# First-quarter products over tokens 0 to 511 placed between two halves of the x loads, in an eight-core decoder layer

### Which function is being tuned?

```python
mod = cond @ w_mod[l] + b_mod[l]                 # cond = silu(c), a vector of 1024
shift, scale, gate = jnp.split(mod, 3, -1)
hn = _rmsnorm(h, norm_g[l]) * (1.0 + scale[:, None, :]) + shift[:, None, :]
u = hn @ w_in[l]                                 # 1024 x 1024 by 1024 x IN_WIDTH
...                                              # four token mixers, gates, merge
h = h + gate[:, None, :] * (merged @ w_out[l])
return _rmsnorm(h, final_g)
```

### Which lines change?

- x tiles 0 to 3 are loaded first, then the first quarter's weights and `w_mod` slabs; x tiles 4 to 7 are loaded behind these, ahead of the second quarter.
- The products of k 0 and 1 over tokens 0 to 511 (n = 0) are made first, while x tiles 4 to 7 are loaded, normalised and transposed through banks 4 to 6. Then come k 0 and 1 over tokens 512 to 1023, and the order of before.
- TensorE multiplies slabs 6 and 7 of quarter 0 and slabs 0 to 3 of quarter 1; VectorE sums the others. Before, TensorE had slabs 0 to 2 of quarter 0.
- The modulation moves to the last 16 columns of bank 7, and the eighth product accumulates in the other 496 columns of that bank in the quarters; its last 16 columns for k 0 to 5 are made at the start of quarter 3, in 18 narrow matmuls. `last_bank` is gone.
- ScalarE calls Sqrt once ahead of the first square; it makes the high part of the first quarter's weights, which VectorE made before. VectorE makes the first three float32 tiles instead of one.
- TensorE's idle stretches are filled with other counts of dummy matmuls (`warm`, `keep_clock`).

```diff
@@ -63,9 +63,13 @@
         CV: 24, CV + 1: 25, BI: 18, BI + 1: 19}
 FIRST = 4
 QUARTERS = 4
-ON_PE = 3
-HN_ORDER = [(n, k) for k in range(KT) for n in range(2)]
+EARLY_X = 4
+ON_PE = ((6, 7), (0, 1, 2, 3), (), ())
+HN_ORDER = [(0, 0), (0, 1), (1, 0), (1, 1)] + [(n, k) for k in range(2, KT) for n in range(2)]
+HN_F32_BY_VECTOR = (0, 1, 2)
 MOD_BANK = 7
+MOD_AT = HALF - 4 * QUARTERS
+MOD_COLS = slice(MOD_AT, HALF)
 OWN_AT = {AG: 0, BQ: 2, BG: 4, CQ: 6, CG: 7, DG: 9}
@@ -86,6 +90,19 @@
         def sem(name):
             return ctx.enter_context(nc.semaphore(name))
...
+        def x_bank(i, h):
+            if i < EARLY_X:
+                return 2 * ((i + 1) % 3) + h
+            return 4 + (2 * (i - EARLY_X) + h) % 3
         counts = {}
@@ -459,16 +476,23 @@
         @block.sync
         def _(sp):
             sp.dma_start(par[:, :], ins["params"]).then_inc(s_params_landed, 16)
...
+            def load_x(i):
                 sp.dma_start(slot(XT + i), x_d[0, i * P:(i + 1) * P, :]).then_inc(s_x_landed[i], 16)
+            for i in range(EARLY_X):
+                load_x(i)
             for q in range(QUARTERS):
+                if q == 1:
+                    for i in range(EARLY_X, NT):
+                        load_x(i)
                 src = w_in_d[0, q * 2 * P:(q + 1) * 2 * P, AK * P:(AK + FIRST) * P].rearrange("(k p) c -> p k c", p=P)
                 sp.dma_start(w4_raw[q], src).then_inc(s_w_landed[q % 2], 16)
                 for k in range(KT):
...
                     src = w_mod_d[0, k * P:(k + 1) * P, 0:2 * D].rearrange("p (g c) -> p g c", g=2)
                     sp.dma_start(w_mod[k].rearrange("p (g c) -> p g c", g=2),
                                  src[:, :, q * 2 * P:(q + 1) * 2 * P]).then_inc(s_w_mod_landed[k], 16)
@@ -613,90 +637,124 @@
             def turn_x(i):
                 pe.wait_ge(s_xn_ready, i + 1)
                 for h in range(2):
...
                     for k4 in range(4):
                         k = 4 * h + k4
...
+                        last = pe.transpose(bank[x_bank(i, h)][:, k4 * P:(k4 + 1) * P],
                                             slot(XT + i)[:, k * P:(k + 1) * P], ident)
                     last.then_inc(s_xn_turned, 1)
...
+            def mod_column(q, o):
+                at = MOD_AT + 4 * q + o
+                return bank[MOD_BANK][:, at:at + 1]
+            def slab_modulation(q, k):
+                pe.wait_ge(s_w_mod_landed[k], 16 * (q + 1))
                 for o in range(4):
...
+                    last = mm(mod_column(q, o), w_mod[k][:, o * P:(o + 1) * P], cond[:, k:k + 1],
+                              start=False, stop=(q == 0 and k == ON_PE[0][-1]), skip_group_check=True)
                 last.then_inc(s_mod_read, 1)
...
+            def summed_modulation(q):
+                pe.wait_ge(s_mod_acc, summed(q))
                 for o in range(4):
...
+                    last = mm(mod_column(q, o), acc[q][:, o * P:(o + 1) * P], ones_column,
+                              start=(q == 0 and o == 0), stop=(q > 0), skip_group_check=True)
+                if q:
+                    last.then_inc(s_mod_done, 1)
+            def product(b, k, w, h, at=None, start=False, stop=False):
+                q, c, first = k // 2, b % 4 * P, b // 4 * HALF
+                if at is None:
+                    at = slice(0, MOD_AT if b == MOD_BANK and k < KT - 2 else HALF)
+                return mm(bank[b][:, at], w[q][:, k % 2, c:c + P], h[:, k, first + at.start:first + at.stop],
+                          start=start, stop=stop, skip_group_check=(b == MOD_BANK))
             def first_products(z):
                 n, k = HN_ORDER[z]
...
-                banks = range(4) if n == 0 else range(4, MOD_BANK)
...
+                q = k // 2
+                seam = z % 4 == 3 and q + 1 < QUARTERS
+                banks = range(4) if n == 0 else range(4, MOD_BANK if seam else MOD_BANK + 1)
                 pe.wait_ge(s_hn_hi_ready, z + 1)
                 for b in banks:
...
+                    product(b, k, w4_hi, hn_hi, start=(k == 0 and b != MOD_BANK))
                 pe.wait_ge(s_w4_lo_ready, q + 1)
                 for b in banks:
...
+                    product(b, k, w4_lo, hn_hi)
                 pe.wait_ge(s_hn_lo_ready, z + 1)
                 for b in banks:
...
+                    last = product(b, k, w4_hi, hn_lo, stop=(k == KT - 1))
                     if k == KT - 1:
                         last.then_inc(s_proj_done, 1)
...
+                if seam:
+                    pe.wait_ge(s_gains_ready, q + 2)
+                    product(MOD_BANK, k, w4_hi, hn_hi)
+                    product(MOD_BANK, k, w4_lo, hn_hi)
+                    product(MOD_BANK, k, w4_hi, hn_lo)
+                if z == 4 * (QUARTERS - 1):
+                    for k in range(KT - 2):
+                        product(MOD_BANK, k, w4_hi, hn_hi, at=MOD_COLS)
+                        product(MOD_BANK, k, w4_lo, hn_hi, at=MOD_COLS)
+                        product(MOD_BANK, k, w4_hi, hn_lo, at=MOD_COLS)
+            def keep_clock(count):
                 for _ in range(count):
...
+                    mm(bank[MOD_BANK][:, 0:P], ident, lru_w[:, 0, :], start=False, stop=False, skip_group_check=True)
+            def warm(count):
+                for _ in range(count):
+                    mm(bank[6][:, P:2 * P], ident, ident, start=True, stop=True)
             pe.wait_ge(s_ident_landed, 16)
             warm(20)
             pe.wait_ge(s_cond_ready, 1)
...
+            for i in range(EARLY_X):
                 turn_x(i)
...
                 warm(3)
...
+            for k in range(1, KT - len(ON_PE[0])):
+                pe.wait_ge(s_mod_acc, k)
+                warm(3)
+            summed_modulation(0)
+            for k in ON_PE[0]:
+                slab_modulation(0, k)
             warm(3)
...
+            pe.wait_ge(s_low_k_turned, EARLY_X)
+            pe.wait_ge(s_high_k_turned, EARLY_X)
+            pe.wait_ge(s_w4_hi_ready, 1)
+            first_products(0)
+            first_products(1)
+            pe.wait_ge(s_lru_w_zero, 1)
+            for i in range(EARLY_X, NT):
+                turn_x(i)
+                if i - EARLY_X < len(ON_PE[1]):
+                    slab_modulation(1, ON_PE[1][i - EARLY_X])
+                keep_clock(2)
             pe.wait_ge(s_low_k_turned, NT)
...
+            pe.wait_ge(s_high_k_turned, NT)
+            first_products(2)
+            pe.wait_ge(s_mod_acc, summed(1) - 1)
+            keep_clock(3)
+            summed_modulation(1)
+            first_products(3)
+            for q in range(1, QUARTERS):
                 pe.wait_ge(s_w4_hi_ready, q + 1)
                 for z in range(4 * q, 4 * q + 4):
...
                     if z % 4 == 3 and q + 1 < QUARTERS:
...
+                        summed_modulation(q + 1)
                     first_products(z)
...
-            last_bank()
             pe.wait_ge(s_tables_landed, TAB_DMAS)
             pe.wait_ge(s_lru_w_landed, 128)
             project((4, 5, 6))
@@ -1257,6 +1315,10 @@
             nc.scalar.activation(cond, pcs("c"), ACT.Silu).then_inc(s_cond_ready, 1)
             after(s_cond_ready)
+            def first_w_high(q):
+                act.wait_ge(s_w_landed[q % 2], 16 * (q // 2 + 1))
+                nc.scalar.activation(w4_hi[q], w4_raw[q], ACT.Copy).then_inc(s_w4_hi_ready, 1)
             def square_of_x(i):
                 act.wait_ge(s_x_landed[i], 16)
                 nc.scalar.activation(scratch, slot(XT + i), ACT.Square, accum_out=ssq[:, i:i + 1])\
@@ -1272,28 +1334,25 @@
             def low_k_turned(i):
                 act.wait_ge(s_xn_turned, 2 * i + 1)
                 nc.scalar.activation(x_turned[:, 0:4, i * P:(i + 1) * P],
...
+                                     bank[x_bank(i, 0)][:, :].rearrange("p (k t) -> p k t", t=P), ACT.Copy)\
                     .then_inc(s_low_k_turned, 1)
+            nc.scalar.activation(rs2, pc("eps"), ACT.Sqrt)
             square_of_x(0)
             square_of_x(1)
             root_of_two(0)
...
+            square_of_x(2)
+            low_k_turned(0)
+            square_of_x(3)
+            root_of_two(2)
+            low_k_turned(1)
+            first_w_high(0)
+            low_k_turned(2)
+            low_k_turned(3)
             def hn_high(z):
                 n, k = HN_ORDER[z]
...
+                if z not in HN_F32_BY_VECTOR:
                     if z >= 4:
                         act.wait_ge(s_hn_lo_ready, z - 3)
                     nc.scalar.activation(hn_f32[z % 4], x_turned[:, k, halves(n)], ACT.Identity, scale=gs[:, k:k + 1],
@@ -1311,8 +1370,25 @@
                 nc.scalar.activation(slot(PROJ[ct])[:, halves(n)], bank[q][:, :], ACT.Copy).then_inc(s_evac, 1)
                 act.wait_ge(s_evac, after(s_evac))
+            act.wait_ge(s_gains_ready, 1)
+            act.wait_ge(s_low_k_turned, EARLY_X)
+            hn_high(0)
+            hn_high(1)
+            square_of_x(4)
+            square_of_x(5)
```

(135 more changed lines are left out.)

36 lines of the change are left out of this document (removed).

### What did one profiled run look like?

How to read it: one execution, slowest core, us unless ns; L and a number is a source line. 1 busy time by engine, 2 the same in 40 slices (tenths; PEclk the granted TensorE clock), 3 DMA queues, 4 the chain that set the end, 5 groups by cost and what they waited for, 6 DMA issues and landing times.

```text
span 459.5 us, 11956 instructions; the slowest of 8 cores (452.6 to 459.5 us)
## 1 busy us (share of the span) xinstructions
PE 429.9 (94%) x5230; PEld 302.2 (66%) x5230; DVE 301.5 (66%) x606; ACT 162.5 (35%) x286; POOL 59.5 (13%) x46
## 2 busy tenths in 40 slices
PE   6889899999999999989999999999999999969884
PEld 6777787888577579988945575556645545535543
DVE  0678982799996999745285665556376454647733
ACT  4915556311623628170301424052341342401212
POOL 0000012077424144721000000000000000000000
PEclk9999999999999999999999999999999999979898
DMA  7987961011203101160078657774254544696221
GB/s 204 297 240 236 285 210 46 0 47 32 61 23 114 47 23 47 46 186 3 12 209 210 194 187 230 190 239 127 55 175 142 149 128 142 166 247 201 81 90 46
DMA packets 35700, 61.66 MB, mean 134 GB/s; under 512 B 3520, under 2 KB 24256, under 8 KB 35648
## 3 DMA queue, kind: packets, MB, share of 16 engines
q1 hardware_dynamic: 34064, 55.59, 41.7%
q10 hardware_dynamic: 1584, 5.31, 3.6%
HBM read 60.36 MB, written 0.52 MB: 133 GB/s over the span
## 4 chain that ended last, share of the span: by engine, by line
PE 77%; DVE 8%; ACT 6%; DMA 3%; SPq 2%; issue 2%; ACTq 0%; DVEq 0%
PE bank L574 15%; PE bank L833 12%; PE bank L596 9%; DMA slots<-in_w_mod 3%; PE bank L848 3%; PE bank L1245 3%; PE bank L1093 3%; PE bank L1079 3%; PE bank L645 2%; PE bank L654 2%; PE bank L649 2%; DVE slots L1603 2%; PE bank L778 2%; PE bank L733 1%; PE bank L1152 1%
## 5 line engine op out<-in xcount | busy, mean ns | idle before, releaser
L833 PE MATMUL bank<-slots,hn_own 128*128 128x512 f32 x128 | 68.9, 632 | 1.3 <-ACT merge_sig L1396 1.3
L574 PE MATMUL bank<-hn_hi,w_hi 128*128 128x512 f32 x96 | 38.9, 405 | 0.0
L1540 ACT ACTIVATE slots<-stage,tab 128x128 f32<-128x128 f32 x16 | 5.6, 396 | 92.5 <-DVE stage L2133 92.5
L574 PE MATMUL bank<-hn_hi,w_lo 128*128 128x512 f32 x96 | 38.0, 396 | 0.0
L574 PE MATMUL bank<-hn_lo,w_hi 128*128 128x512 f32 x96 | 38.0, 395 | 0.0
L549 POOL CAST w_hi<-w_raw 128x512 fp32r<-128x512 f32 x20 | 18.1, 907 | 152.7 <-DMA w_raw<-in_w_in 66.0
L551 POOL TENSOR_TENSOR w_lo<-w_raw,w_hi 128x512 fp32r<-128x512 f32 x20 | 37.4, 1868 | 1.6
L596 PE MATMUL bank<-w_hi,hn_hi 128*128 128x256 f32 x128 | 37.4, 292 | 0.0
L596 PE MATMUL bank<-w_lo,hn_hi 128*128 128x256 f32 x128 | 35.8, 279 | 0.0
L596 PE MATMUL bank<-w_hi,hn_lo 128*128 128x256 f32 x128 | 35.7, 279 | 0.0
L1346 ACT ACTIVATE slots<-bank 128x512 f32<-128x512 f32 x20 | 11.5, 598 | 60.4 <-PE bank L574 46.7
(11 more groups left out here) (327 smaller groups left out, 931.1 us busy)
## 6 DMA issues: line engine op xcount, KB each, us to landing
slots<-in_w_in SPq DMA_DIRECT2D x32, 512.0 KB, 4.0
slots<-in_w_mod SPq DMA_DIRECT2D x32, 256.0 KB, 6.6
w_raw<-in_w_in SPq DMA_DIRECT2D x20, 256.0 KB, 2.8
slots<-in_x SPq DMA_DIRECT2D x9, 512.0 KB, 10.0
slots<-in_w_branch SPq DMA_DIRECT2D x8, 512.0 KB, 4.3
slots<-in_w_out SPq DMA_DIRECT2D x5, 512.0 KB, 4.0
w_raw<-in_w_in SPq DMA_DIRECT2D x4, 512.0 KB, 8.8
slots<-in_w_in SPq DMA_DIRECT2D x16, 128.0 KB, 2.9
```

Source lines behind the costliest of these rows:

```text
L574: last = mm(bank[banks[n]][:, :], w[p][:, k4, :], h[:, k, n * HALF:(n + 1) * HALF], start=(p == 0 and k4 == 0 and q == 0), stop=(p == 1 an ...
L833: last = mm(bank[n][:, :], hn_own[:, k, 1:], w[:, n * HALF:(n + 1) * HALF], start=(k == 0), stop=(k == KT - 1))
```

### What were the times without the change?

| what | before |
|---|---|
| time, median of 3 runs | 463.12 us (462.48 to 463.4) |
| time of the profiled execution | 461.35 us |
| span of its slowest core (core 5) | 459.5 us |
| TensorE busy, share of that span | 429.9 us, 94% |
| VectorE busy | 301.5 us, 66% |
| ScalarE busy | 162.5 us, 35% |
| GpSimd busy | 59.5 us, 13% |
| mean granted TensorE clock of core 5 | 0.986 |
| chain that ended last | TensorE 77%, VectorE 8%, ScalarE 6%, DMA 3% |
| first quarter's first product starts | 35.38 us |
| tile 4 of the projection (`project_tile`) starts | 86.77 us |

### Did it help?

Slower: a run takes 2.3% more time than it did.

The kernel became slower: 474.11 us against 463.26 us before on the same chip, a ratio of 1.023 (95% interval 1.020 to 1.026). A second comparison of the same kernel, on another chip, gave 1.018 (1.016 to 1.020), about 8 us. The profiled execution took 473.77 us; its slowest core, core 7, has a span of 471.9 us. Executions with a die in a disturbed state are left out of all ratios.

The account below looks back on a forecast made before the run. TensorE's order was taken to set the pace: quarter 1 7.5 us earlier, then 37.1 us instead of 37.3, plus 0.5 us of waiting, a gain of about 7 us. Forecast 456.2 us, range 452.5 to 460.8.

Parts of the forecast that it names:

- quarter 1 of the modulation starting near 42 us instead of 49.5: Ahead of quarter 1: after the n = 1 products with the second modulation, 6.5 us, it starts 7.5 us earlier.
- quarter 0's modulation complete near 20.5 us and the first products near 22.5: Start of the kernel: four x tiles loaded behind quarter 0's last slab, worth 6.8 us, let both come earlier.
- The first products, 5.6 us: Two n = 0 products on TensorE, six passes of 0.93 us each, ending near 28 us while other x tiles land.
- its strongest risk: TensorE's clock falls with fewer dummy matmuls; some 14 us of products take twice as long, near 470 us; slower: 0.11.
- The other x tiles ready at about 35 us: Ahead of the n = 1 products: squaring, normalising, turning and copying last until about 35 us; ScalarE's squares alone 4 x 1.05.
- What follows on TensorE hardly changes: Quarter 1 to tile 4: 37.1 us instead of 37.3, from 36 passes 33.5, two modulations 1.6, narrow matmuls about 2.
- 0.5 of waiting: Ahead of tile 4: 0.5 us added because the eighth product is no longer a 5.6 us tail behind which banks are emptied.

### Why was the prediction wrong?

The forecast was 456.2 us, a gain of 7, with quarter 1 of the modulation starting near 42 us instead of 49.5 and an unchanged stretch behind it. Measured were 474.1 us (before: 463.3), quarter 1 at 51.1 us, and tile 4, the first projection tile behind the quarters, at 92.9 us instead of 86.8, in the slowest core.

**The main cause.** Before, almost all squaring, normalising and turning of the eight x tiles went on while quarter 0's transfers were still landing, so it cost next to nothing. With four of the tiles loaded behind the slabs, this work stands between quarter 0's modulation and quarter 1. In the median core the way from modulation 0 to modulation 1 (TensorE's start on the summed slabs of quarters 0 and 1) grew from 12.4 us to 24.3 us, and the earlier start of 7.1 us did not pay for it: modulation 1 came 4.8 us later. In the slowest core 9.4 us of this way, from 34.5 to 43.9 us, belong to the four tiles in TensorE's list: 3.7 us of turning, 3.2 of quarter 1's slabs and 2.2 of fillers (dummy matmuls), which the change put between the turnings, and 0.3 of waiting.

With the early products and the new load order alone, and the eighth product put back behind the quarters, the kernel was still 1.1% slower than before, of the 1.8% that the whole change cost on a second chip. The products ahead of the late tiles are not to blame: with these moved behind the turning of the tiles the kernel took 480.1 us against 469.8 on the same chip, as TensorE then idled 4.5 us and worked on at the lower level of its clock, 1.2 GHz. With the four slabs given to VectorE, modulation 1 came only 1.4 us earlier, and VectorE became the pace. No run put back the load order alone or left out the fillers, so what each of these costs by itself is open.

**The step that failed first: quarter 0's modulation complete near 20.5 us and the first products near 22.5.** They came at 25.7 and 27.3 us. The forecast took 27.28 us in the trace before for the landing of the quarter's last slab and subtracted the 6.8 us that four x tiles are worth. But at 27.28 us VectorE's wait for its first slab ended, the fourth of eight; its other four sums followed without a wait, and the last slab landed at 30.1 us. From the kernel before:

```profile
27.30 0.48 DVE L1601 TENSOR_SCALAR slots<-slots,small 128x512 f32<-128x512 f32 x1 [2.32 <-DMA slots<-in_w_mod]
...
29.09 3.11 DVE L1603 SCALAR_TENSOR_TENSOR slots<-slots,small 128x512 f32<-128x512 f32 x4
```

In the kernel after, the last slab landed at 23.0 us. So the transfers came 7.1 us earlier, about as forecast (5.6 in the median core), but the place from which this was counted was 2.8 us too early. The work behind the slabs was put at nothing. VectorE began its six sums at 18.4 us, behind its copies of x tile 3, and ended them at 22.8. Behind them TensorE made three groups of narrow matmuls, 2.7 us, one after the other; then gain, shift and the high part followed. From the kernel after:

```profile
18.42 0.48 DVE L1677 TENSOR_SCALAR slots<-slots,small 128x512 f32<-128x512 f32 x1
...
18.94 3.90 DVE L1679 SCALAR_TENSOR_TENSOR slots<-slots,small 128x512 f32<-128x512 f32 x5
```

**The first products, 5.6 us: they took 7.3,** at a granted clock of 0.85 from 20 to 30 us. From 26 to 30 us it was 0.57 to 0.79 in all eight cores; before, it fell at the first products in two. The forecast named a falling clock as its strongest risk, but gave it 14 us of products at half speed; what this core paid here was under 2 us.

**The other x tiles ready at about 35 us: the products of the other tokens started at 43.9.** Squares, normalising, turning and copying were counted on ScalarE alone, as if TensorE were free. TensorE follows one list, and the turnings stand behind the early products, which ended at 34.5 us, not 28. Then came four times 0.87 to 1.09 us of turning, 0.79 of slab and 0.55 of fillers: 9.4 us where the forecast left 7. ScalarE's list was not free either: x tile 4 landed at 24.3 us and was squared at 27.7, behind the high parts that wait for gain and shift. Squares ahead of these were not tried. Together these steps make the 9.1 us by which quarter 1 missed the forecast: 4.8 of late start, 1.7 of slower products, 2.4 of TensorE's list, and 0.2 behind it.

**"What follows on TensorE hardly changes", 37.1 us and 0.5 of waiting: it took 41.8 us in the slowest core, 40.0 in the median core.** The 18 narrow matmuls cost 2.1 us, as forecast. The wait ahead of tile 4 was 2.0 us, not 0.5: ScalarE's two exponentials and their table load lie between the copies of banks 3 and 4, and the eighth product behind the quarters had hidden them. The Trainium skill, page "ScalarE: Activation LUTs", section "What ACT_TABLE_LOAD costs", gives a table load about 1283 ns; the row here has 1.28 us. With the exponentials moved ahead of the copies the wait was 0.9 us, and tile 6 started 2.2 us earlier. The rest is a clock of 0.92 and 0.87 in the quarters of two cores, and a subtraction of VectorE that took 1.05 us longer while GpSimd read SBUF. With the eighth product in the quarters as the only change, the kernel was 0.55% slower: tile 4 came 3.0 us later. So this part loses by itself.

**What held.** Quarter 0's transfers came earlier by about the forecast time. The three quarters ran back to back on TensorE but for one wait of 0.8 us, and the delay of this stage carried to the end: at tile 6, the third tile behind the quarters, the median core was 7.7 us behind, of about 8 us in total on the second chip. Some 2 to 3 us more on the first chip, behind this stage, stay unexplained.

### What carries over to other kernels?

Before a load is put back in the order, list the work that its data sets off on every engine and ask what hides it now: here the work on four tiles cost next to nothing while other transfers were landing, and behind them their turning and what was put between took 9.4 us of TensorE. Sum each engine's own list over the new critical interval; it lasts at least as long as the longest list, whichever engine has it. Read a DMA entry of the chain by what it released: that transfer need not be the last of its group. And when a tail is spread over earlier stages, look at what the tail was hiding on the other engines, here copies of banks and a table load.

### What did the runs show of the hardware?

- A wait of 2.0 us of TensorE was followed by a granted clock of 0.57 over the next 4 us in one core, and five of eight cores took 24.0 us from tile 4 to tile 6, against 22.5 in the other three. With the same wait one to six of eight cores lost it in other runs; with a wait of 0.9 us all eight kept the clock.
- With the early products moved behind the turnings, TensorE waited 4.5 us for a tile; the granted clock was 0.83 from 20 to 30 us, 0.50 from 30 to 40, 0.82 from 40 to 50 and 1.00 behind that. The kernel took 10 us longer than the whole change, where 1 to 3 were expected.
- 18 matmuls of 16 columns, each with a weight load of its own, took 2.1 us, 0.12 us each, against 0.23 us for one of 512 columns.
- A subtraction of VectorE with two inputs in SBUF took 1.74 us instead of 0.69 while a subtraction of GpSimd read SBUF.
